# First state copies on another engine, and a new order of the small work around them

## What was changed

The first state of each direction is copied out of PSUM by ScalarE, between the decayed values and the new values of step 0, where VectorE did it. VectorE makes the factors of chunks 4 to 7 (half 1, backward units alone) ahead of those of chunks 0 to 3, and the first output product waits for the first of the two halves only. The factors of the tokens of head h+1 are computed behind the first last sum and a second sum, not ahead of both. In step 3 ScalarE applies the silu of the values behind taking the projection and rounding the next weights. VectorE's split of weight 2 moves from the first to the second part of step 4; the one of weight 3 stays where it was.

```diff
--- before.py
+++ after.py
@@ -92,7 +92,7 @@
 EARLY_MMS = 12
 FILL_FROM = 2
 FILL_SLOTS = 3 * NC - FILL_FROM
-SPLIT_STEPS = ((4, 2), (7, 3))
+SPLIT_STEPS = (((4, 1), 2), ((7, 0), 3))
 FILL_STEPS = ((0, 0, 1), (0, 1, 3), (1, 0, 4), (1, 1, 6), (2, 0, 7))
 SUB_FROM = (1, 1)
 SUB_WEIGHT = (2, 1)
@@ -1035,7 +1035,7 @@
                             own = c % OWN_CH
                             pe.wait_ge(vn_out[d], h * IN_CH + (i if d == FWD else i - OUT_CH) + 1)
                             if more and i == 0:
-                                pe.wait_ge(low_done, h * 2 + 4)
+                                pe.wait_ge(low_done, h * 2 + 3)
                             pe.matmul(o_bank[:, own * P:(own + 1) * P], qkt[:, unit_of(c, d), :], v_new[:, d, :],
                                       start=(i == 0), stop=(d == BWD and c < OWN_CH),
                                       skip_group_check=True).then_inc(od_made[d], 1)
@@ -1543,8 +1543,6 @@
                     split(B0 + 4 * (h + 2) + 1, 1)
                 for g in range(2):
                     add_rows(g, second_made, 6, second_out)
-                if more:
-                    token_factors(h + 1)
                 for g in range(UNIT_GROUPS):
                     dve.wait_ge(fin_made, G0 + (g + 1))
                     u = slice(4 * g, 4 * g + 4)
@@ -1562,8 +1560,10 @@
                     mv.then_inc(fin_out, 1)
                     if g == 0:
                         add_rows(2, second_made, 6, second_out)
+                        if more:
+                            token_factors(h + 1)
                 if more:
-                    for half in range(2):
+                    for half in (1, 0):
                         make_low(h + 1, half)
 
 
@@ -1576,7 +1576,7 @@
                         convolve(h + 1, 2, 3, 2)
                     if more > 1:
                         for step, which in SPLIT_STEPS:
-                            if (step, 0) == (i, part):
+                            if step == (i, part):
                                 split(B0 + 4 * (h + 2) + which, which % 2)
                     if (i, part) >= SUB_FROM:
                         slots = [(n, e) for n in range(NC) for e in range(2) if (n, e) >= SUB_FROM]
@@ -1596,18 +1596,15 @@
                                 op1=ALU.add).then_inc(r_out[d], 1)
                     background(i, 0)
                     for d, c in ends(i):
-                        if i == LAST[d]:
+                        if i == 0 or i == LAST[d]:
                             continue
                         dve.wait_ge(ds_made[d], moves(h, d) + (i + 1))
-                        if i == 0:
-                            dve.tensor_copy(state[:, d, :], psum[6 + d][:, P:2 * P]).then_inc(st_out[d], 1)
-                        else:
-                            dve.wait_ge(st_out[d], moves(h, d) + i)
-                            dve.scalar_tensor_tensor(
-                                out=state[:, d, :], in0=state[:, d, :],
-                                scalar=gate_h[:, EGL, d, c:c + 1],
-                                in1=psum[6 + d][:, P:2 * P], op0=ALU.mult,
-                                op1=ALU.add).then_inc(st_out[d], 1)
+                        dve.wait_ge(st_out[d], moves(h, d) + i)
+                        dve.scalar_tensor_tensor(
+                            out=state[:, d, :], in0=state[:, d, :],
+                            scalar=gate_h[:, EGL, d, c:c + 1],
+                            in1=psum[6 + d][:, P:2 * P], op0=ALU.mult,
+                            op1=ALU.add).then_inc(st_out[d], 1)
                     if more and i == Q_SUMS_AT:
                         take_q_eps(h + 1)
                     background(i, 1)
@@ -2014,6 +2011,10 @@
                             act.activation(v_dec[:, d, :], psum[4 + d][:, 0:P], ACT.Copy,
                                            scale=(gate_h[:, KDX, FWD, c:c + 1],
                                                   tokens(h)[:, KDX_R2, c:c + 1])[d]).then_inc(vd_out[d], 1)
+                    if i == 0:
+                        for d in range(DIRS):
+                            act.wait_ge(ds_made[d], moves(h, d) + 1)
+                            act.activation(state[:, d, :], psum[6 + d][:, P:2 * P], ACT.Copy).then_inc(st_out[d], 1)
                     for d, c in ends(i):
                         if d == FWD:
                             act.activation(v_new[:, d, :], psum[4 + d][:, 0:P],
@@ -2025,12 +2026,12 @@
                         take_keys(h + 1, KEYS_AT.index(i))
                     if more > 1 and i == OUTER_DECAYS_AT:
                         decays(h + 2, IN_UNITS, OUT_CH)
-                    if more and i == SILU_V_AT:
-                        silu(h + 1, 2)
                     if more > 1:
                         for which, n, step in FILL_STEPS:
                             if step == i and which < 2:
                                 take_projection(h + 2, which, n)
+                    if more and i == SILU_V_AT:
+                        silu(h + 1, 2)
                 if more:
                     rest_of_front(h + 1, more > 1)
                 else:
```

## The computation

```python
kb = kc * bc[..., None]
A = jnp.where(strict, jnp.einsum('bhncd,bhnsd->bhncs', kb, kc) * decay, 0.0)
sol = lax.linalg.triangular_solve(A, rhs, left_side=True, lower=True, unit_diagonal=True)
...
def step(state, xs):
    qk_i, qd_i, w_i, u_i, kd_i, gl_i = xs
    v_new = u_i - jnp.einsum('bhcd,bhde->bhce', w_i, state)
    out = jnp.einsum('bhcd,bhde->bhce', qd_i, state) + jnp.einsum('bhcs,bhse->bhce', qk_i, v_new)
    state = state * jnp.exp(gl_i)[..., None, None] + jnp.einsum('bhcd,bhce->bhde', kd_i, v_new)
    return state, out

state0 = jnp.zeros((B, H, DK, DV), jnp.float32)
```

## Baseline

| quantity | value |
|---|---|
| time of the kernel before, 3 runs | median 1518.54 us, 1451.6 to 1597.31 us |
| the profiled execution, time | 1450.84 us |
| the profiled execution, span of the slowest core | 1448.5 us |
| spans of the 8 cores | 1438.8 to 1448.5 us |
| mean granted TensorE clock, by core | 0.946 to 0.956 of full speed |
| TensorE matmul busy | 1273.2 us, 88% |
| VectorE busy | 841.4 us, 58% |
| ScalarE busy | 596.9 us, 41% |
| GpSimd busy | 252.2 us, 17% |

### One profiled run, no edit

How to read it: one execution, slowest core, us unless ns; L and a number is a source line. 1 busy time by engine, 2 the same in 40 slices (tenths; PEclk the granted TensorE clock), 3 DMA queues, 4 the chain that set the end, 5 groups by cost and what they waited for, 6 DMA issues and landing times. The chain is left out here.

```text
span 1448.5 us, 19320 instructions; the slowest of 8 cores (1438.8 to 1448.5 us)
## 1 busy us (share of the span) xinstructions
PE 1273.2 (88%) x7255; PEld 1094.0 (76%) x7255; DVE 841.4 (58%) x1724; ACT 596.9 (41%) x1325; POOL 252.2 (17%) x156
## 2 busy tenths in 40 slices
PE   3999999999999999995879879898889898986866
PEld 1778888888888888884656768787778787875755
DVE  5532255225532354226567796878787878788623
ACT  3344433433343433443234534545454545454322
POOL 1311112111211121112232412010101010100103
PEclk9999999999999999998889989999999999998779
DMA  7512111122112210203230331212121212121002
GB/s 207 90 30 59 53 51 30 45 59 60 39 35 60 60 45 29 60 20 112 74 94 3 91 75 36 55 48 55 48 55 48 55 48 55 48 55 41 11 30 88
DMA packets 75139, 81.77 MB, mean 56 GB/s; under 512 B 30848, under 2 KB 59656, under 8 KB 74792
## 3 DMA queue, kind: packets, MB, share of 16 engines
q1 hardware_dynamic: 75048, 80.55, 21.2%
HBM read 70.31 MB, written 10.22 MB: 56 GB/s over the span
## 5 line engine op out<-in xcount | busy, mean ns | idle before, releaser
L571 PE MATMUL bank<-h_hi,w_hi 128*128 128x512 f32 x672 | 274.9, 409 | 5.5 <-POOL w_lo L2128 5.5
L571 PE MATMUL bank<-h_hi,w_lo 128*128 128x512 f32 x672 | 264.3, 393 | 0.0
L571 PE MATMUL bank<-h_lo,w_hi 128*128 128x512 f32 x672 | 263.2, 392 | 0.0
L2128 POOL TENSOR_TENSOR w_lo<-w_raw,w_hi 128x1024 fp32r<-128x1024 f32 (+1 forms) x64 | 149.8, 2342 | 612.5 <-ACT w_hi L1762 612.5
L1205 DVE SCALAR_TENSOR_TENSOR arena<-bank,arena 128x384 f32<-128x384 f32 (+2 forms) x96 | 51.7, 538 | 249.1 <-PE bank L642 248.9
L571 PEld LDWEIGHTS bank<-h_hi,w_hi 128*128 128x128 f32 x672 | 127.4, 190 | 29.1 <-issue 6.2
L571 PEld LDWEIGHTS bank<-h_hi,w_lo 128*128 128x128 f32 x672 | 126.8, 189 | 28.0
L571 PEld LDWEIGHTS bank<-h_lo,w_hi 128*128 128x128 f32 x672 | 127.5, 190 | 22.6
L1762 ACT ACTIVATE w_hi<-w_raw 128x1024 fp32r<-128x1024 f32 (+1 forms) x88 | 89.6, 1021 | 68.7 <-PE bank L571 43.1
L1799 ACT ACTIVATE arena<-bank 128x512 f32<-128x512 f32 (+1 forms) x96 | 50.3, 524 | 147.8 <-PE bank L654 147.4
L599 PE MATMUL bank<-h_hi,w_hi 128*128 128x512 f32 x240 | 104.3, 435 | 4.6 <-POOL w_lo L2128 2.5
(11 more groups left out here) (242 smaller groups left out, 2447.0 us busy)
## 6 DMA issues: line engine op xcount, KB each, us to landing
w_raw<-d_wA SPq DMA_DIRECT2D x40, 512.0 KB, 3.9
w_raw<-d_wB SPq DMA_DIRECT2D x40, 512.0 KB, 3.8
arena<-d_xT SPq DMA_DIRECT2D x16, 512.0 KB, 8.4
arena<-gate_rows SPq DMA_DIRECT2D x24, 256.0 KB, 4.8
arena<-xch SPq DMA_DIRECT2D x8, 528.0 KB, 4.3
xch<-arena SPq DMA_DIRECT2D x4, 528.0 KB, 6.2
xch<-arena SPq DMA_DIRECT2D x8, 264.0 KB, 4.7
arena<-bias_copies SPq DMA_DIRECT2D x16, 128.0 KB, 6.8
```

What stands on the lines that cost most here:

```text
L571: mm = pe.matmul(ps_proj[n][:, :], wt, ht, start=(r == 0), stop=(r == per - 1))
L2128: pool.tensor_tensor(w_lo[:, b, 0:n], w_raw[:, b, 0:n], w_hi[:, b, 0:n].bitcast(F32), ALU.subtract).then_inc(w_lo_done, 1)
```

## Timing with the edit

The edit saved 0.72% of the run time.

| | before | after |
|---|---|---|
| time, median of 5 runs | 1453.5 us (1448.79 to 1597.31) | 1442.26 us (1440.69 to 1595.55) |
| profiled execution, time | 1450.84 us | 1441.84 us |
| span of the slowest core | 1448.5 us | 1439.1 us |
| mean granted clock, by core | 0.946 to 0.956 | 0.944 to 0.953 |
| VectorE busy | 841.4 us | 831.8 us |

The ratio of after to before is 0.9928, 95% interval 0.9912 to 0.9944: 0.7% faster, about 10.5 us. Two of the five runs of each kernel were slow ones (in the kernel after, with the cores of one half of the chip at a mean granted clock of 0.79 to 0.85), and the ratio leaves them out. A head starts here with TensorE's first transpose of its inverses, and heads are counted from 0. The seven stretches from the start of head 0 to the start of head 7 took 497.9 us before and 486.0 us after, mean of the 8 cores. So the whole gain lies there.

What follows compares the result with a forecast made beforehand. TensorE bounds most of a 71.76 us head, a VectorE chain its end; 0.6 + 1.3 = 1.9 us for each of six heads and 0.6 for the seventh, 12 us off 1450.8, give 1439 us, range 1426 to 1452.

Steps and rivals of the forecast that it cites:

- About 0.6 us of the wait at step 0 goes: Head start: of TensorE's 1.5 us wait for all twelve factors, about 0.6 us goes, in each of seven heads.
- The 0.48 us of copies: Step 0: the first state's copies come off VectorE, 0.48 us; ScalarE has room for them there.
- Moving the token factors lets the factors start some 0.4 us earlier: Head start: with the token factors moved, the twelve factors can start an estimated 0.4 us earlier.
- VectorE's wait of 2.7 us in step 4 vanishes, TensorE's 2.0 us stays: Step 4: VectorE's 2.7 us wait for the rounding vanishes, substitution portions move in; TensorE's 2.0 us wait for ScalarE stays.
- VectorE comes to the end of the substitution some 3 us earlier, so the next head starts 1.3 us earlier: Head end: substitution ends some 3 us earlier, output sums about 2, next head starts about 1.3 us earlier, for six heads.
- the chain at the head's end: Over VectorE: end of substitution, output sums, ScalarE's roots, attention factors, next head's start; waits of 1.5 and 1.0 us go.
- The way to slower: Step 0 copies delay the first output product, TensorE's clock falls, steps run 1 us longer in seven heads: 1458 us.

## Looking back

### Why the prediction gave the right time with two steps wrong

The prediction was 1439 us, 1426 to 1452; the measured median is 1442.26 us. Its sum had two terms for each head: 0.6 us at the start and 1.3 us at the end. The traces show 1.4 us up to step 2, 0.1 us in steps 2 to 7 and nothing at the end (means of heads 1 to 5, counted from 0). The total came out right by luck, as two misses in opposite directions nearly cancel.

The main cause of the gain: the way from the last sums of one head's inverses to step 1 of its recurrence got shorter on VectorE and on TensorE at once. VectorE's part, from the first factor to the right-hand side of step 1, went from 7.74 to 6.40 us (0.4 us for the copies that went to ScalarE, 0.94 us as a tap of the convolution no longer starts behind GpSimd's fill), and TensorE's first output product no longer stands 1.5 us for all twelve factors. TensorE reads the state of step 2 1.31 us earlier by the median of heads 1 to 5, 1.41 us by the mean; over the seven heads this is 10.7 of the 11.9 us that they saved. Neither half does this alone: with only the copies moved to ScalarE the reading came 0.45 us earlier (ratio 0.9982, interval reaching 1), with only the order of the factors turned 0.16 us later (ratio 1.0025, interval holding 1), and with both 0.93 us earlier (ratio 0.9963). The remaining 0.38 us agree with the token factors moved back, which let the first new values start 0.33 us earlier; that piece was not run alone.

Point by point:

- *About 0.6 us of the wait at step 0 goes:* the term of the sum was mis-sized, though the wait did shrink by that much: 1.50 us became 0.53 us before the first output product and 0.31 us before the projections. The start of a head gained 1.4 us, as the term looked at TensorE's wait alone. The 0.48 us of copies were named but put into no sum, although VectorE goes straight from them to the convolution that the right-hand side of step 1 stands behind, and the 0.94 us by which GpSimd's fill lengthened the first tap was not seen. The tap's 1.68 us stood in the trace of before, where VectorE's other tap of that size takes 0.75 us. With only the fill held back behind the tap, the tap took 0.74 us, and TensorE's reading for step 2 came 0.41 us earlier (ratio 0.9966, interval 0.9936 to 0.9996).
- *Moving the token factors lets the factors start some 0.4 us earlier:* right; 0.24 us by the mean and 0.33 by the median.
- *VectorE's wait of 2.7 us in step 4 vanishes, TensorE's 2.0 us stays:* right, both to the tenth. What the prediction had no term for: behind that wait stood VectorE's state update of step 4, for which TensorE waited 0.7 us in heads where its granted clock was full in step 4 (27 of 40 before). In such heads steps 2 to 7 took 29.27 us after and 29.89 before. Only 16 of 40 heads were such after the change, and in the others nothing was gained (30.49 and 30.54 us), so 0.1 us is left by the mean.
- *VectorE comes to the end of the substitution some 3 us earlier, so the next head starts 1.3 us earlier:* this step failed. The substitution ended 1.78 us after the start of the values' transposes, before and after. Its portions are tied to the steps: those of step 7 stand behind that step's right-hand side, which waits for TensorE's reading of the state, so time saved in step 4 ends as a wait for TensorE ahead of the next update. From the transposes of the values to the next head's start were 8.87 us before and 8.85 after (means of heads 1 to 5). With the silu put back ahead of the rounding the last stretch stayed at 8.5 us (median), and the head grew by 0.14 us. With five substitution instructions carried from step 7 to step 4 the end came 1.65 us earlier, ScalarE's wait of 1.5 us for the output sums and TensorE's of 1.0 us for the attention factors vanished, and the head got 1.36 us shorter by the mean, 1.15 of it in the last stretch. So the chain at the head's end was read rightly; what feeds it was not.
- *The way to slower, that the copies ahead of the new values hold up the first output product, the clock falls and steps grow by 1 us:* the product does wait 0.54 us for the new values, but it waited 1.5 us for the factors before, so nothing grew up to step 2. TensorE's granted clock did fall in step 4 in more heads (24 of 40, where it was 13); no run here shows whether the copies have a part in that.

### What to carry to other kernels

Where an engine works in portions tied to the steps of another, an idle stretch saved inside a step doesn't by itself bring the end of the portions forward: here it turned into waits for the other engine, until work was moved into it from behind the last meeting point. Such a saving shortens the step itself only where the other engine was waiting at its end, and with two levels of granted clock that can differ from head to head, so look at the heads by form and not at their median alone. Where two engines each have a path of nearly the same length to a meeting point, price the pair, not the parts: the parts alone gave 0.2% (not clear of noise) and nothing, the pair 0.4%, and the whole change 0.7%. And compare one instruction's duration over its own places in the trace: an outlier of 1.68 us among 0.75 us points to something beside it.

### What the runs showed of the hardware

A VectorE `tensor_scalar` over 128x1024 float32 in SBUF and a GpSimd fill of 128x1536 float32 lengthen each other by their order. Fill started 0.25 us ahead: tap 1.68 us, fill 1.39 us. Tap started 0.15 us ahead: tap 0.74 us, fill 1.92 us. Fill started after the tap's end: 0.74 and 1.38 us. The one that starts later pays, as if it began its work when the other is done: in the kernel before, the fill ended at 1104.96 us and the tap at 1105.50 us, 0.54 us later; in the kernel after, the tap ended at 1097.21 us and the fill at 1098.54 us, 1.33 us later.

The Trainium skill, "SBUF — State Buffer", section "Who interferes with whom", says that a VectorE `tensor_scalar` in a two-port mode and a GpSimd instruction exclude each other on a shared pair of SBUF ports for a whole instruction, and that the order of issue decides which one is blocked. That the later one of the two pays agrees with it, though the 0.54 us are less than the 0.74 us that the tap takes alone; that the tap ran in such a mode is not shown by the trace itself.

TensorE's granted clock in step 4 was full in some heads and 0.79 to 0.84 on the mean in others, in one and the same execution. In the kernel after, the step took 6.60 us with TensorE busy for 4.61 us in one head, and 8.17 us with 6.18 us busy in another.
